# A hybrid decoder step on one core: TensorE's loops over the heads and over the second half of the output projection written as straight code

## Chip, core and metric

One core of a Trainium2 chip runs the whole step as one program. The metric is the device time of an execution in microseconds. Lower is better.

## The reference

528 prompt tokens (16 learned meta tokens ahead of 512) and 64 sample tokens (8 sequences of 8) pass one decoder layer, all in float32. Cut to what matters:

```python
def reference(...):
    h = layer_norm(concatenate([meta, x_prompt]), ln_emb_g, ln_emb_b)     # and x_sample
    rq, rk, rv, rg, sq, sk, sv = split(h @ w_in)                          # 2048 -> 5376
    # head group A: 4 retention heads, dk = dv = 256, chunks of 16, 4 x 128 and the sample
    scores = (q @ k.T) * decay
    out = scores @ v + q_decay * (q @ state)
    state = g ** C * state + (k * k_decay).T @ v
    # head group B: 16 query heads of 64, 2 kv heads, window of 128, a sink for each head
    probs = sink_softmax(q @ k.T / 8, mask, sink); swa = probs @ v
    mixed = concatenate([head_group_norm(out) * silu(rg), swa])
    h = layer_norm(ALPHA * h + mixed @ w_out, ln_mix_g, ln_mix_b)         # 2048 -> 2048
    f = (silu(h @ w_ffn_gate) * (h @ w_ffn_up)) @ w_ffn_down              # hidden size 5632
    return layer_norm(ALPHA * h + f, ln_ffn_g, ln_ffn_b)                  # and the states and caches
```

## The kernel before

Activations lie transposed, features on the partitions and the 592 tokens along the free axis. A large product is made of *blocks* (128 output features) and each block of four *pieces*, q = 0 to 3: a piece is 512 rows of the weights by 128 columns, 256 KB. Each float32 operand is split into a high and a low part, and a product is the sum of high times high, high times low and low times high. So a piece is 4 row tiles x 3 products x 2 halves of the tokens = 24 matmuls of 288 or 296 columns.

Each piece passes four engines. SyncE loads it to `raw`, ScalarE casts it to `wh` (line 1072), VectorE subtracts to get `wl` (line 1476), TensorE multiplies it (`piece`, line 617, for the input projection; `out_piece`, line 643, for the output projection) and counts `piece_used`, which frees `wh` and `wl` of that q for the next block. Semaphores carry running counts. Each engine has its own program, written as a list of calls in `hymba_step_kernel`, and nothing but these counts ties the programs together.

The order of the work:

- The input is normed and turned, and head 0 is computed in straight code: `values_keys_queries(0)` and `prompt(0)`.
- The heads 1 to 3 follow in a loop of three passes on every engine (line 786 on TensorE, 1173 on ScalarE, 1634 on VectorE, 2086 on GpSimd; SyncE's loop at 563 has four). In pass i, `values_keys_queries(i + 1, i)` makes the six blocks of values, keys and queries of head i + 1; between its pieces `sample_step` does what head i still has to do for the sample tokens. Its step 0 is `part_c(h, 4)`, two transposes of head i's last prompt chunk (line 720), behind the first piece. Step 1, `sample_out` (lines 732 and 736), is behind the second piece, and `sample_state` (line 749) behind the fourth and later ones. `prompt(i + 1)` makes the two gate blocks of head i + 1 and, between their eight pieces, the retention of its prompt chunks: `part_a`, `part_b` and `part_c`. The last work of a pass on TensorE is `part_c(h, 3)`, line 720.
- The post-loop code finishes head 3 between the blocks of the window attention, and the window attention runs between these blocks and the output projection's first half (the rows of `w_out` that belong to the retention heads).
- The output projection's second half (the attention rows) is eight groups of four pieces. The first is straight, with `column_sums` behind its first piece. The other seven are a loop on TensorE (line 980), with loops of their own on ScalarE (1312), VectorE (1789) and GpSimd (2197).
- Layer norm, the FFN's gate and up products (`product`, line 1012, straight code on TensorE), the down product (`down`, line 629, in loops) and the last layer norm.

Inside a loop a count to wait for depends on the pass, so it is computed into a register ahead of the wait. `wait_apart` does this where several waits meet at one instruction:

```python
def wait_apart(eng, s, count, met=vec_ready, n=1):
    if isinstance(count, int):
        eng.wait_ge(s, count)
        return
    count = eng.to_reg(count)
    eng.wait_ge(met, n)
    eng.wait_ge(s, count)
```

Of the kernel before, what the change touches and what calls it, by code (L numbers as in the profile page):

```python
# [19 lines left out]
HEADS, DK = 4, 256  # L20
# [14 lines left out]
KT = D // P  # L35
# [119 lines left out]
def hymba_step_kernel(nc, I, O):  # L155
# [10 lines left out]
    with ExitStack() as ctx:  # L166
# [435 lines left out]
        def _(pe):  # L602
# [30 lines left out]
            def out_piece(b, q, use, half, ks=(0, KP)):  # L633

                if ks[0] == 0:
                    pe.wait_ge(piece_lo, b * 4 + (q + 5))
                    if q % 2 == 0:
                        pe.wait_ge(g_free[q // 2], use)
                for k in range(*ks):
                    kk = half * (KT // 2) + q % 2 * KP + k  # L640
                    for w, x, one in ((wh, mh, q % 2 == 0 and k == 0), (wh, ml, False), (wl, mh, False)):
                        for n in range(2):
                            mm = pe.matmul(G[:, q // 2, n, 0:NL], w[:, q, k, :], x[:, kk, M0 + n * NL:M0 + (n + 1) * NL],  # L643
                                           start=one, stop=(q % 2 == 1 and k == KP - 1 and w is wl))
                if ks[1] == KP:
                    mm.then_inc(piece_used, 1)
# [117 lines left out]
            def values_keys_queries(h, last=None):  # L764

                for z in range(1 if last is None else 0, 6):
                    for q in range(SLOTS):
                        piece(h * RET_BLOCKS + z, q, z % 2, h * 4 + (U_IN + z // 2), xh, xl, t0=M0 if z >= 4 else 0)
                        if last is not None:
                            sample_step(last, 4 * z + q)  # L770

            def prompt(h):

                for t in range(8):
                    z = 6 + t // 4
                    piece(h * RET_BLOCKS + z, t % 4, z % 2, h * 4 + (U_IN + 3), xh, xl, t0=M0)
                    if 2 <= t:
                        part_a(h, t - 2)
                    if 3 <= t:
                        part_b(h, t - 3)  # L780
                    if 5 <= t:
                        part_c(h, t - 4)

            values_keys_queries(0)
            prompt(0)
            with pe.Fori(0, HEADS - 1) as i:
                values_keys_queries(i + 1, i)
                prompt(i + 1)

# [179 lines left out]
            def column_sums(x, bank=0):  # L969
                for n in range(2):  # L970
                    mm = pe.matmul(A[:, bank + n, 0:NL], ones[:, :], x[:, n * NL:(n + 1) * NL], start=True, stop=True)
                return mm

            pe.wait_ge(osm_lo, 1)
            for q in range(SLOTS):
                out_piece(B_OUT + KT // 2, q, U_OUT2, 1)
                if q == 0:
                    pe.wait_ge(ones_ready, 3)
                    column_sums(yb[:, 0, :]).then_inc(shift_part, 1)
            with pe.Fori(1, KT // 2) as i:  # L980
                for q in range(SLOTS):
                    out_piece(i + (B_OUT + KT // 2), q, i + U_OUT2, 1)

# [1286 lines left out]
```

## Time and profile before

| | |
|---|---|
| median of 3 runs | 2720.81 us |
| lowest and highest | 2719.97 and 2722.87 us |
| the profiled execution's own time | 2720.7 us |
| its span, first to last instruction | 2719.0 us |
| mean granted clock of TensorE in it | 0.978 |
| TensorE (PE) busy | 2568.9 us, 94% |
| VectorE (DVE) busy | 1521.7 us, 56% |
| ScalarE (ACT) busy | 883.3 us, 32% |
| GpSimd (POOL) busy | 323.9 us, 12% |

The span is that of one execution under the profiler. "PE" is TensorE's matmuls, "PEld" its weight loads, which run beside them. Matmuls are pipelined and their ends are modelled, so that consecutive ones overlap in the rows and it is the distance of their starts that tells the pace. Register and branch instructions are not shown. A wait is put down to what released it; "issue" means that nothing which the profile shows did.

### The profile page before, as it was taken

To read this page: it belongs to the slowest core of one execution; us is meant where nothing else is said; L and a number is where in the kernel's file an instruction comes from. 1 tells how busy PE (TensorE), PEld (TensorE's weight loads), DVE (VectorE), ACT (ScalarE), POOL (GpSimd) and SP (SyncE) were. 2 spreads that over 40 slices of the span, in tenths; PEclk is the share of its full clock that TensorE was granted. 3 is DMA by queue.
4 is the path that set the end of the run, shared out by engine and by line. 5 is a ranking of instruction groups with operands and counts; after the bars stand their busy time and mean duration, and the time that the engine had idled before them with its cause. 6 is when DMAs were issued, how large, how long until landed. Compare 5 with 4: busy or idle time off the path is not lost.

```text
span 2719.0 us, 48241 instructions
## 1 busy us (share of the span) xinstructions
PE 2568.9 (94%) x18737; PEld 2476.8 (91%) x18737; DVE 1521.7 (56%) x2171; ACT 883.3 (32%) x1440; POOL 323.9 (12%) x325
## 2 busy tenths in 40 slices
PE   6999999999999994599999999999999999999995
PEld 5989898988778893599999999999999999999995
DVE  6334343434665456566666666666666544444446
ACT  4222222223443223334343333333333322222222
POOL 5102020202431173000000000000000000000000
PEclk9999999999999996799999999999999999999997
DMA  5323232322122222133333333333333633333332
GB/s 160 90 75 121 72 120 67 123 88 69 54 56 75 68 79 100 62 102 111 102 111 104 109 107 106 109 104 110 103 111 111 202 99 102 116 102 98 102 113 78
DMA packets 326502, 271.55 MB, mean 100 GB/s; under 512 B 11472, under 2 KB 310944, under 8 KB 324912
## 3 DMA queue, kind: packets, MB, share of 16 engines
q1 hardware_dynamic: 309904, 208.70, 25.1%
q0 software_dynamic: 15760, 55.76, 5.9%
q10 hardware_dynamic: 688, 4.85, 0.5%
q8 instruction: 124, 2.03, 0.3%
q14 instruction: 26, 0.21, 0.0%
HBM read 236.69 MB, written 33.03 MB: 99 GB/s over the span
## 4 chain that ended last, share of the span: by engine, by line
PE 89%; DVE 6%; ACT 2%; issue 1%; POOL 1%; DMA 0%; ACTq 0%; DVEq 0%; POOLq 0%
PE G L629 21%; PE G L1012 18%; PE A L1012 18%; PE G L617 18%; PE G L643 7%; PE A L749 1%; ACT lg L1211 1%; PE A L707 1%; PE A L703 1%; PE A L736 1%; POOL xl L2043 0%; DVE yo L2030 0%; PE A L799 0%; DVE yo L2025 0%; PE A L856 0%
## 5 line engine op out<-in xcount | busy, mean ns | idle before, releaser
L1012 PE MATMUL G<-oph,uh 128*128 128x288 f32 x1232 | 372.9, 303 | 68.3 <-DVE ul L1849 63.2
L629 PE MATMUL G<-fh,wh_d 128*128 128x288 f32 x1408 | 415.7, 295 | 0.0
L629 PE MATMUL G<-fl,wh_d 128*128 128x288 f32 x1408 | 415.5, 295 | 0.0
L629 PE MATMUL G<-fh,wl_d 128*128 128x288 f32 x1408 | 413.2, 293 | 0.0
L1476 DVE TENSOR_TENSOR wl<-raw,wh 128x512 fp32r<-128x512 f32 x200 | 163.9, 823 | 420.3 <-ACT wh L1072 420.0
L1012 PE MATMUL G<-opl,uh 128*128 128x288 f32 x1232 | 369.3, 300 | 0.0
L1012 PE MATMUL G<-oph,ul 128*128 128x288 f32 x1232 | 368.2, 299 | 0.0
L1012 PE MATMUL A<-oph,uh 128*128 128x288 f32 x1232 | 366.1, 297 | 0.0
L1012 PE MATMUL A<-opl,uh 128*128 128x288 f32 x1232 | 363.5, 295 | 0.0
L1012 PE MATMUL A<-oph,ul 128*128 128x288 f32 x1232 | 362.2, 294 | 0.0
L617 PE MATMUL G<-xh,wh 128*128 128x288 f32 (+1 forms) x1344 | 304.9, 308 | 5.7 <-issue 4.2
L1849 DVE TENSOR_TENSOR ul<-unit_raw,uh 128x1024 fp32r<-128x1024 f32 x176 | 215.3, 1223 | 166.6 <-ACT uh L1347 166.6
L1012 PEld LDWEIGHTS G<-oph,uh 128*128 128x128 f32 x1232 | 236.7, 192 | 74.0 <-DVE ul L1849 70.6
L1072 ACT CAST wh<-raw 128x512 fp32r<-128x512 f32 x232 | 143.2, 619 | 459.8 <-PE G L617 329.7
L617 PE MATMUL G<-xl,wh 128*128 128x288 f32 (+1 forms) x1344 | 290.5, 298 | 0.0
L617 PE MATMUL G<-xh,wl 128*128 128x288 f32 (+1 forms) x1344 | 289.7, 297 | 0.0
L1979 DVE TENSOR_TENSOR yb<-yb,G 128x576 f32 (+1 forms) x160 | 120.8, 755 | 263.6 <-PE G L629 263.6
L629 PEld LDWEIGHTS G<-fl,wh_d 128*128 128x128 f32 x1408 | 265.5, 189 | 0.0
L629 PEld LDWEIGHTS G<-fh,wl_d 128*128 128x128 f32 x1408 | 264.7, 188 | 0.0
L629 PEld LDWEIGHTS G<-fh,wh_d 128*128 128x128 f32 x1408 | 264.4, 188 | 0.0
L1849 DVE TENSOR_TENSOR ul<-t,uh 128x1024 fp32r<-128x1024 f32 x132 | 160.0, 1225 | 171.1 <-ACT uh L1347 171.1
L617 PEld LDWEIGHTS G<-xh,wh 128*128 128x128 f32 x1344 | 215.9, 189 | 30.4 <-issue 27.3
(272 smaller groups left out, 4681.1 us busy)
## 6 DMA issues: line engine op xcount, KB each, us to landing
unit_raw<-in_w_ffn_gate SPq DMA_DIRECT2D x44, 1024.0 KB, 7.0
unit_raw<-in_w_ffn_up SPq DMA_DIRECT2D x44, 1024.0 KB, 6.9
raw_d<-in_w_ffn_down SPq DMA_DIRECT2D x176, 256.0 KB, 2.7
raw<-in_w_in SPq DMA_DIRECT2D x168, 256.0 KB, 2.9
raw<-in_w_out SPq DMA_DIRECT2D x64, 256.0 KB, 2.7
f_dram<-cu POOLq DMA_DIRECT2D x22, 576.0 KB, 3.2
f_raw<-f_dram POOLq DMA_DIRECT2D x11, 1152.0 KB, 6.5
states<-in_state_ret POOLq DMA_DIRECT2D x32, 256.0 KB, 4.5
```

Of the source, the lines that this page charges most:

```text
L617: mm = pe.matmul(G[:, par, n, 0:nt], w[:, q, k, :], x[:, kk, t0 + n * nt:t0 + (n + 1) * nt], start=one, stop=(kk == KT - 1 and w is wl))
L629: mm = pe.matmul(G[:, q % 2, n, 0:NL], w[:, q, k, :], x[gs][:, k, n * NL:(n + 1) * NL], start=one, stop=(k == KP - 1 and w is wl_d))
L643: mm = pe.matmul(G[:, q // 2, n, 0:NL], w[:, q, k, :], x[:, kk, M0 + n * NL:M0 + (n + 1) * NL], start=one, stop=(q % 2 == 1 and k == KP - ...
L703: pe.matmul(A[0:n, 2, 0:DK], q_rot[:, k, t0:t0 + n], state[:, k, :], start=(k == 0), stop=False)
L707: mm = pe.matmul(A[:, 3, k * DK:(k + 1) * DK], kd[0:n, c % 2, k * P:(k + 1) * P], vt[0:n, c % 2, :], start=True, stop=True)
L736: mm = pe.matmul(A[g * TS // 2:(g + 1) * TS // 2, 2, 0:DK], qm[:, k, g, b * GB:(b + 1) * GB, :].rearrange("p u t -> p (u t)"), states[:, g ...
L749: mm = pe.matmul(A[:, bank, k * DK:(k + 1) * DK], kb[0:TS, b % 2, k * P:(k + 1) * P], vt_s[0:TS, :], start=True, stop=True)
L1012: mm = pe.matmul(out, w[slot][:, k, :], x[:, k, :], start=(one and k == 0 and n == 0), stop=(k == HK - 1 and n == 2), skip_group_check=True)
L1072: act.copy(to[:, q], of[:, q]).then_inc(piece_hi, 1)
L1476: dve.tensor_tensor(to[:, q], of[:, q], f32(high[:, q]), ALU.subtract).then_inc(piece_lo, 1)
L1849: dve.tensor_tensor(ul[slot][:, :, :], src, f32(uh[slot][:, :, :]), ALU.subtract).then_inc(unit_lo, 1)
L1979: return dve.tensor_tensor(y, y, gl(q % 2), ALU.add)
```

## The change

Two of TensorE's loops, `pe.Fori`, become Python loops. The program of the passes is then written out one after the other, with constants for counts, block numbers and head numbers. The other engines' programs stay as they are, and so do TensorE's loops of the down product.

```diff
@@ -783,7 +783,7 @@
 
             values_keys_queries(0)
             prompt(0)
-            with pe.Fori(0, HEADS - 1) as i:
+            for i in range(HEADS - 1):
                 values_keys_queries(i + 1, i)
                 prompt(i + 1)
 
@@ -977,7 +977,7 @@
                 if q == 0:
                     pe.wait_ge(ones_ready, 3)
                     column_sums(yb[:, 0, :]).then_inc(shift_part, 1)
-            with pe.Fori(1, KT // 2) as i:
+            for i in range(1, KT // 2):
                 for q in range(SLOTS):
                     out_piece(i + (B_OUT + KT // 2), q, i + U_OUT2, 1)
 
```

On TensorE, at the end of a pass over the heads (`part_c`'s two transposes on line 720, then the loop's own instructions on line 786; `-` is before, `+` the change, and the waits of an instruction stand behind it):

```order
-L515 REGISTER_ALU [waits out_normed,vec_ready]
-L720 MATMUL A<-ident,yn 128x128 [waits vec_ready,out_kept,scores_decayed]
+L720 MATMUL A<-ident,yn 128x128 [waits out_kept,scores_decayed,out_normed]
 L720 MATMUL A<-ident,yn 128x128
-L786 REGISTER_ALU
-L786 COMPARE_AND_BRANCH
+L617 MATMUL G<-xh,wh 128x296 [waits g_free0,piece_lo]
+L617 MATMUL G<-xh,wh 128x296
+L617 MATMUL G<-xl,wh 128x296 x2
```

The register instruction, the loop's add and its branch are gone, and the next pass's first piece stands right behind the transposes. No matmul has changed its place among the others.

On TensorE, at the start of the first pass and behind its first piece (line 515 is `wait_apart`, lines 608 and 610 are waits of `piece`):

```order
-L786 UNCONDITIONAL_BRANCH
-L786 ISA
-L610 ISA [waits piece_lo]
-L617 MATMUL G<-xh,wh 128x296 [waits g_free0]
+L617 MATMUL G<-xh,wh 128x296 [waits g_free0,piece_lo]
 L617 MATMUL G<-xh,wh 128x296
 L617 MATMUL G<-xl,wh 128x296 x2
```

The entry of the loop goes, and the two waits of the first matmul stand at one instruction.

On TensorE, in the loop of the output projection's second half, at its start:

```order
-L980 UNCONDITIONAL_BRANCH
-L980 ISA
-L638 REGISTER_ALU [waits piece_lo]
-L643 MATMUL G<-mh,wh 128x288 [waits g_free0]
+L643 MATMUL G<-mh,wh 128x288 [waits g_free0,piece_lo]
 L643 MATMUL G<-mh,wh 128x288
 L643 MATMUL G<-ml,wh 128x288 x2
```

Here too the waits and the matmuls stay, and the loop's entry, a register instruction for each piece and the branch back go. The instructions of the four other engines are the same and in the same order.

## Rows read from the trace of the kernel before

**Rows 1.** Busy time of each engine, from the page.
```profile
PE 2568.9 (94%) x18737; PEld 2476.8 (91%) x18737; DVE 1521.7 (56%) x2171; ACT 883.3 (32%) x1440; POOL 323.9 (12%) x325
```

**Rows 2.** TensorE's waits: us in total, times, longest us.
```profile
PE G L1012 <- DVE ul L1849: 63.2, 6, 33.1
...
PE G L617 <- issue: 4.2, 2, 2.2
...
PE G L643 <- DVE ml L1765: 3.5, 1, 3.5
...
PE A L1052 <- issue: 0.5, 1, 0.5
```

**Rows 3.** TensorE's timeline at the first return: start us, us, instruction [idle before].
```profile
295.36 0.38 PE L720 MATMUL A<-ident,yn 128*128 128x128 f32 x2
297.75 0.54 PE L617 MATMUL G<-xh,wh 128*128 128x296 f32 x2 [2.01 <-issue]
...
301.27 0.38 PE L617 MATMUL G<-xh,wh 128*128 128x296 f32 x1
```

**Rows 4.** TensorE's timeline at the second return.
```profile
431.70 0.38 PE L720 MATMUL A<-ident,yn 128*128 128x128 f32 x2
434.26 0.85 PE L617 MATMUL G<-xh,wh 128*128 128x296 f32 x2 [2.18 <-issue]
...
439.26 0.38 PE L617 MATMUL G<-xh,wh 128*128 128x296 f32 x1
```

**Rows 5.** Windows: length, busy PE PEld DVE ACT POOL, PEclk, DMA share, GB/s.
```profile
161.25:297.50 136.25, 134.50 (x937) 124.91 (x935) 56.52 (x99) 37.06 (x67) 23.76 (x25) 1.00 0.32 98
297.60:434.10 136.50, 134.33 (x934) 124.92 (x934) 56.22 (x98) 35.48 (x64) 23.75 (x25) 1.00 0.32 96
434.20:569.80 135.60, 135.53 (x933) 126.36 (x934) 55.20 (x94) 33.90 (x62) 23.78 (x25) 0.99 0.31 95
...
434.26:437.76 3.50, 3.50 (x14) 3.50 (x15) 0.91 (x2) 0.00 (x0) 0.75 (x1) 0.52 0.23 80
```

**Rows 6.** TensorE's timeline where head 0 runs into the loop.
```profile
161.16 0.38 PE L720 MATMUL A<-ident,yn 128*128 128x128 f32 x2
161.29 0.52 PE L617 MATMUL G<-xh,wh 128*128 128x296 f32 x2
...
164.94 0.38 PE L617 MATMUL G<-xh,wh 128*128 128x296 f32 x1
```

**Rows 7.** TensorE's timeline where the loop falls through to the code behind.
```profile
569.70 0.38 PE L720 MATMUL A<-ident,yn 128*128 128x128 f32 x2
569.84 0.52 PE L617 MATMUL G<-xh,wh 128*128 128x296 f32 x2
...
573.48 0.52 PE L617 MATMUL G<-xh,wh 128*128 128x296 f32 x2
```

**Rows 8.** The chain that ended last: straight pieces, then the second half's loop.
```profile
923.01 6.57 PE G L643 x48
...
938.78 98.78 PE G L643 x744
```

**Rows 9.** Instruction queue's packets, MB, share: 301 to 439, 922 to 1041, 1150 to 1600 us.
```profile
q8 instruction: 11, 0.18, 0.6%
...
q8 instruction: 2, 0.03, 0.1%
...
q8 instruction: 27, 0.44, 0.4%
```

**Rows 10.** VectorE's timeline around the first return.
```profile
298.41 0.42 DVE L1569 COPY ret_out<-A 128x256 f32<-128x256 f32 x1
301.98 0.69 DVE L1476 TENSOR_TENSOR wl<-raw,wh 128x512 fp32r<-128x512 f32 x1 [3.15 <-ACT wh L1072]
```

**Rows 11.** ScalarE's timeline around the first return.
```profile
301.33 0.62 ACT L1072 CAST wh<-raw 128x512 fp32r<-128x512 f32 x1 [4.26 <-PE G L617]
```

**Rows 12.** TensorE's timeline: the second block's first piece, pass two.
```profile
316.66 0.54 PE L617 MATMUL G<-xh,wh 128*128 128x296 f32 x2
```

## The prediction

> **What bounds the kernel now.** I read the profile's first page, then TensorE's waits, then the two loops of the change.
>
> TensorE is busy for 94% of the span [rows 1]. Its waits come to little over 100 us in all, most of them on VectorE between the output projection and the FFN [rows 2]. Outside such places the end moves by what TensorE's stream of matmuls moves. One line of the waits bears on this change: two idle times on line 617 whose releaser is "issue", 4.2 us together, so no other engine ended them. The reader is to see that there are two of them, and the loop of the heads (three passes) goes back twice.
>
> Where they lie is in TensorE's timeline. After the last transposes of a pass (L720 at 295.36) the first matmuls of the next start at 297.75, and at the second return the two stand at 431.70 and 434.26 [rows 3, 4]. Three passes hold 937, 934 and 933 matmul records [rows 5], each with its weight load. The second return costs more than its gap: from 434.26 to 437.76 the granted clock was 0.52 [rows 5], near the lower of the two levels (1.2 of 2.4 GHz). TensorE had been idle for 2.18 us before it; after the idle time of 2.01 us at the first return it ran at the full clock. So one of two similar gaps was followed by slow matmuls.
>
> **The change, part by part.** *The heads.* The straight code has, instead of "last L720, register add, compare and branch, first L617", just "last L720, first L617". That transition can be seen in the trace of before, twice: where the first copy of the head (straight) runs into the loop, and where the loop falls through into the code behind it. There L617 starts 0.13 and 0.14 us behind the start of L720, and the second piece's first matmul follows 3.65 and 3.64 us later: 3.78 us from the last L720 to the second piece in both [rows 6, 7]. At the returns the same stretch takes 301.27 - 295.36 = 5.91 us and 439.26 - 431.70 = 7.56 us [rows 3, 4]. The gain is 2.13 + 3.78 = 5.91 us. Of the second term, 7.56 - 5.91 = 1.65 us is what it has over the first: 0.17 us of longer gap (2.56 against 2.39) and 1.48 us of slow matmuls. The template already holds a cost: its first piece takes 3.65 us, at a return 3.52 us, since part_c's transposes behind the first piece come to wait a little for VectorE once the gap no longer hides it. That 0.13 us a return is taken off in the 5.91.
>
> *Register instructions of the heads.* Each wait in the loop has its value computed first, and some waits need an instruction more. They go. I cost that at nothing: over the three passes TensorE was busy for 134.50, 134.33 and 135.53 us [rows 5], and the first two of these windows are 136.25 and 136.50 us long, which leaves 1.75 and 2.17 us idle, the gap at the return and no more. The work that hides them is the queue of matmuls ahead of TensorE. Bounds: nothing, to 0.2 us over the whole loop.
>
> *The output projection's second half.* The same edit, with a body of 96 matmuls. The chain of waits holds 744 matmuls in 98.78 us with nothing between them [rows 8]: 132.8 ns each. Straight pieces of the same kind gave 6.57 us for 48 just before, 136.9 ns with their restart [rows 8]. Six returns lie in the 98.78 us and none of them shows. I take 0; the bounds are 0 to 0.3 us.
>
> *More code.* Straight code must be loaded. The instruction queue took 11 packets in the stretch of the heads' second pass and 2 in the second half's loop [rows 9]. So the long body is loaded again at every pass already, and the straight heads load no more than the loop did; the short body is not. In the FFN's straight code 27 packets served 450 us [rows 9], one per 16.7 us, so the second half, 99 us, comes to some 6 packets, 4 more than now. TensorE shows no wait that issue ended in that FFN stretch: the two on line 617 are all that the waits put down to issue, but for 0.5 us at the last outputs [rows 2]. I take 0 for the 4 packets; the upper bound is under the rivals.
>
> The Trainium skill ("Runtime: NRT & Kernel Launch", section Instruction fetch mechanics) says that a taken branch to code outside the window of loaded pages waits for its page, and gives TensorE room for 2048 instructions. By that room alone a pass of 934 weight loads and 934 matmuls would still fit, and its return would be free; the two gaps and the 11 packets speak against that.
>
> *Who takes over.* With the gap gone, ScalarE and VectorE, which keep their loops, must be back in time. VectorE's last work of the pass began at 298.41 and its first of the next at 301.98; ScalarE's first cast there began at 301.33 [rows 10, 11]. So their own returns are over by then at the latest. What that cast and VectorE's subtraction (ready at 302.67) make is weights for the piece four pieces later, which began at 316.66 [rows 12]. If they came at those same times with TensorE 2.1 us ahead, 316.66 - 2.1 - 302.67 = 11.9 us would be left. Late next are only the 0.13 us of part_c above. GpSimd and SyncE follow counts that TensorE's work releases and shift with it. All later stages start from TensorE's progress, so they move earlier as a whole.
>
> **The sum.** 5.91 + 0 + 0 = 5.9 us. The profiled execution took 2720.7 us (span 2719.0 and 1.7 us around it), the median of the runs is 2720.81, a difference of 0.1. The forecast is 2720.8 - 5.9 = **2714.9 us**, 0.22% less. About 0.2% (5.4 us) is what a measurement of this kernel can tell from no change, so this size is just over it.
>
> **The rivals.**
> *No slow matmuls in the median run.* Had the second gap been without them, the gain is 5.91 - 1.48 = 4.43 us: 2716.4 us, within 0.2%. For it: the first gap was without. Against: the profiled execution, which had them, is the median to 0.1 us.
> *Slow matmuls behind both.* 5.91 + 1.48 = 7.39 us: 2713.4 us. The runs of before span 2.9 us, so single executions may differ by such events; the trace shows only one. The skill ("TensorE: Matmul & The Clock Gate", Part 1) says that the number of slow matmuls varies from run to run of one kernel, which would keep both of these cases open.
> *The gap becomes another wait.* Some engine with a loop of its own returns late and TensorE waits for it, or the time is given back later: 2719 to 2721 us. Against it: entry and exit of the loop [rows 6, 7] run without such a wait. But there the other engines enter or leave their loops, they do not return.
> *Only the branch is saved.* The skill ("Advanced Engine Details and Errata", Control Flow Timing) gives a branch about 0.05 us and a compare and branch 0.11 us. By that, eight returns would give some 1.3 us; the rows price two of them at 4.4 us without the clock. As a mechanism of this kernel: the gap would have to be a wait that stays, at 2720 us; it shares the chance of the case above.
> *Slower: code loading stalls TensorE.* The price is the wait at a return, 2.1 to 2.3 us a packet (3.78 us with slow matmuls). If the 4 packets more of the second half stalled so, and as many again in the heads, where reading straight on now competes with 95 to 98 GB/s of data [rows 5], 8 x 2.3 = 18 us would be lost against 5.9 gained: 2733 us. It decides from three stalled packets on (3 x 2.1 = 6.3). Against it: straight code ran before, between and behind the loops without one.
>
> **How the numbers follow.** Forecast (5 to 6.5 us gained) 0.45; slow matmuls behind both returns 0.17; behind neither 0.27; nothing gained 0.07; slower 0.04. The bound of 5.4 us cuts the forecast's own case above its lower edge: I give 0.38 of its 0.45 to faster. Faster: 0.38 + 0.17 = 0.55. Same: 0.07 + 0.27 + 0.07 = 0.41. Slower 0.04. The range takes in both clock cases, 2713.4 to 2716.4, widened by about 1 us for the spread of the runs: 2712.5 to 2717.6. Nothing gained, slower and some of the tails lie outside.
>
> **What would show it.** In the profile after: no issue wait on line 617; three passes of 134.2 us from first L617 to first L617; about 3.8 us from each last L720 to the second piece, at the full clock; the second half again 12.7 us for 96 matmuls; its instruction packets up from 2 to about 6; the wait for VectorE ahead of the FFN still 63 us. Wrong would be a wait in the first pieces of a pass on VectorE or ScalarE, any issue wait within the straight code, or a stage behind the heads that grew by what the heads lost.

## The result and the profile after

The changed kernel took 2714.76 us (median of 10 runs, 2710.61 to 2715.94), the kernel before 2720.4 us beside it (10 runs, 2718.39 to 2723.59). The ratio is 0.9975 with a 95% interval of 0.9965 to 0.9985: faster, by 0.25%. The ratio is one of means: 2713.8 against 2720.65 us, 6.9 us less. The medians lie 5.6 us apart. The forecast was 2714.9 us, 5.9 us less.

The span of the profiled execution is 2713.1 us against 2719.0. Here are TensorE's waits of the changed kernel (engine, line, what for: us in total, times, longest us), which answer to [rows 2].

```profile
PE G L1012 <- DVE ul L1849: 65.7, 6, 33.3
...
PE G L643 <- DVE ml L1765: 3.5, 1, 3.5
...
PE G L617 <- POOL xl L2043: 1.5, 2, 1.3
...
PE A L1052 <- issue: 0.5, 1, 0.5
```

The issue wait on line 617 is gone; what is left on that line lies ahead of the heads. The rest of the list is as it was, but for 2.5 us more ahead of the FFN. TensorE's timeline where the passes meet shows what stands in the gap's place (start us, us, instruction). First the place of [rows 3], then that of [rows 4]:

```profile
296.24 0.38 PE L720 MATMUL A<-ident,yn 128*128 128x128 f32 x2
296.38 0.52 PE L617 MATMUL G<-xh,wh 128*128 128x296 f32 x2
...
300.02 0.38 PE L617 MATMUL G<-xh,wh 128*128 128x296 f32 x1
...
430.45 0.38 PE L720 MATMUL A<-ident,yn 128*128 128x128 f32 x2
430.59 0.52 PE L617 MATMUL G<-xh,wh 128*128 128x296 f32 x2
...
434.23 0.38 PE L617 MATMUL G<-xh,wh 128*128 128x296 f32 x1
```

From the last L720 to the second piece it is 3.78 us in both, where it was 5.91 and 7.56 us. The windows of the three passes, from first L617 to first L617 (length, busy time of PE, PEld, DVE, ACT, POOL, then clock, DMA share, GB/s), answer to [rows 5]:

```profile
162.16:296.38 134.22, 134.22 (x938) 124.88 (x936) 56.01 (x97) 35.49 (x65) 23.76 (x25) 1.00 0.32 98
296.38:430.59 134.21, 134.21 (x937) 124.86 (x936) 56.05 (x97) 35.48 (x65) 23.76 (x25) 1.00 0.32 97
430.59:564.75 134.16, 134.16 (x937) 124.80 (x936) 56.06 (x97) 35.48 (x65) 23.78 (x25) 1.00 0.32 98
```

TensorE is busy for the whole of each window and at the full clock. How the other engines meet the earlier start shows in ScalarE's and VectorE's timelines at the first place, ScalarE's row first; they answer to [rows 10, 11]:

```profile
299.94 0.62 ACT L1072 CAST wh<-raw 128x512 fp32r<-128x512 f32 x1 [2.00 <-PE G L617]
```

```profile
299.29 0.41 DVE L1569 COPY ret_out<-A 128x256 f32<-128x256 f32 x1
300.60 0.69 DVE L1476 TENSOR_TENSOR wl<-raw,wh 128x512 fp32r<-128x512 f32 x1 [0.89 <-ACT wh L1072]
```

VectorE starts 1.31 us after its last work of the pass, as soon as ScalarE's cast is done, where it took 3.57 us before. ScalarE's first cast waited for TensorE in both traces, and VectorE's first subtraction for that cast, not for their own loops. The second half's matmuls in the chain that ended last, beside [rows 8]:

```profile
927.73 6.13 PE G L643 x24
...
934.86 98.79 PE G L643 x744
```

The 744 matmuls take 98.79 us against 98.78: writing out that loop moved nothing. The piece ahead of them took 6.13 us where the same piece took 4.69 us in the trace of before, more of its matmuls being slow. So the total has parts that lie outside the two loops of the change. By the starts in the chains, stage by stage, after against before: +0.88 us ahead of the heads, -5.97 us from head 0's to head 3's `sample_out`, +1.17 us to the second half's loop, -1.99 us from its end to the down product (the layer norm and the FFN's first pieces, where TensorE waits and starts again slow), and nothing else above 0.01 us. They sum to -5.9 us, because the parts outside the heads happen to cancel in this pair of profiles.

### The profile page after: what moved, and what is told of

Read it like the earlier page. It is cut to its first block, busy times and chain, and to the rows that moved or that the text cites. A ratio compares the mean times of both kernels' runs of the same rounds, so it can differ in the third digit from the quotient of the medians.

```text
span 2713.1 us, 47909 instructions
## 1 busy us (share of the span) xinstructions
PE 2564.8 (95%) x18737; PEld 2473.2 (91%) x18737; DVE 1521.6 (56%) x2171; ACT 883.6 (33%) x1440; POOL 324.4 (12%) x325
## 4 chain that ended last, share of the span: by engine, by line
PE 89%; DVE 6%; ACT 3%; issue 1%; POOL 1%; DMA 0%; DVEq 0%; ACTq 0%
PE G L629 21%; PE G L1012 18%; PE A L1012 18%; PE G L617 18%; PE G L643 7%; PE A L749 1%; ACT lg L1211 1%; PE A L707 1%; PE A L703 1%; PE A L736 1%; POOL xl L2043 0%; DVE small L1497 0%; DVE yo L2030 0%; PE A L799 0%; DVE yo L2025 0%
## 5 line engine op out<-in xcount | busy, mean ns | idle before, releaser
L617 PE MATMUL G<-xh,wh 128*128 128x288 f32 (+1 forms) x1344 | 304.6, 308 | 1.5 <-POOL xl L2043 1.5
L617 PE MATMUL G<-xl,wh 128*128 128x288 f32 (+1 forms) x1344 | 290.2, 297 | 0.0
L617 PE MATMUL G<-xh,wl 128*128 128x288 f32 (+1 forms) x1344 | 289.3, 296 | 0.0
L1072 ACT CAST wh_d<-raw_d 128x512 fp32r<-128x512 f32 x176 | 109.0, 621 | 413.8 <-PE G L629 413.8
```

What stands on the lines that cost most here:

```text
L617: mm = pe.matmul(G[:, par, n, 0:nt], w[:, q, k, :], x[:, kk, t0 + n * nt:t0 + (n + 1) * nt], start=one, stop=(kk == KT - 1 and w is wl))
L1072: act.copy(to[:, q], of[:, q]).then_inc(piece_hi, 1)
```

## Experiments

In the tables below, *heads* is the time from the start of head 0's `sample_out` (line 736) to the start of head 3's, by the chain of waits. It spans the three passes and both returns.

**The changed kernel again.** No edit.

> The changed kernel once more, for a second profile and more times. Theory (two returns of the heads' loop each cost TensorE 2.1 to 2.3 us, and one of them about 1.5 us of slow matmuls besides): 4.4 to 7.4 us under the kernel before, ratio 0.9973 to 0.9984; in the profile no issue wait on line 617. Since 3 of 10 runs of it took 2710.7 and 7 took about 2715, this profile may fall in either group; if it is the short one, the difference of 4 us must show at a place outside the heads and the second half, as a shorter or missing stretch of slow matmuls. Rival (the gain is scatter): ratio 0.999 to 1.000.

Ratio 0.9970 (0.9959 to 0.9982): the gain is confirmed, and it came out a little larger than the expected 0.9973 to 0.9984. Span of the profile 2709.0 us, 4.1 us below the first profile, and heads 402.66 us against 402.58. The 4 us lie elsewhere: 0.4 ahead of the heads, 2.4 between heads and second half, 0.4 in it, 0.9 in layer norm and FFN. Between heads and second half the trace of the first profile has slow matmuls in two places, 260 and 356 us behind head 3's `sample_out`; this one has them only in the second, and for a shorter time (pairs of 0.68 us over 1.9 against 6.1 us).

**The heads alone.** The first hunk of the change only.

```diff
-            with pe.Fori(0, HEADS - 1) as i:
+            for i in range(HEADS - 1):
```

> Only the heads' loop is written out, the output projection's second half keeps its loop. Theory: all of the gain is here, ratio 0.9973 to 0.9984 as with both, the two issue waits gone. Rival (the second half's loop costs too, hidden in the pace of its matmuls): less gain than both_again by 0.5 us or more, and 744 matmuls of line 643 in more than both_again's time.

Ratio 0.9969 (0.9957 to 0.9981), as with both, and again just under the expected range. The 744 matmuls of line 643 took 98.39 us here with the loop and 98.39 us without it in both_again. The four `sample_out` in its chain, and below them the four of the kernel before:

```profile
169.75 3.58 PE A L736 x32
...
303.97 3.58 PE A L736 x32
...
438.19 3.58 PE A L736 x32
...
572.41 3.58 PE A L736 x32
```

```profile
169.01 3.58 PE A L736 x32
...
305.35 3.58 PE A L736 x32
...
443.35 3.58 PE A L736 x32
...
577.56 3.58 PE A L736 x32
```

Heads 402.66 us, 134.22 a pass. Before, the two passes behind a return took 136.34 and 138.00 us, and the one without a return 134.21. All of the gain that can be placed is here.

**The second half alone.** The second hunk only.

```diff
-            with pe.Fori(1, KT // 2) as i:
+            for i in range(1, KT // 2):
```

> Only the output projection's second half is written out, the heads keep their loop. Theory: nothing gained, ratio 0.9995 to 1.0005, the two issue waits of about 2 us stay on line 617 and the 744 matmuls of line 643 take 98.8 us as before; instruction packets in that stretch go from 2 to about 6. Rival (eight returns of 0.16 us): 1 us less; rival (code loading stalls): an issue wait on line 643 and up to 9 us more.

Ratio 1.0001 (0.9991 to 1.0010). TensorE's waits, the chain and the instruction queue in the second half's stretch (926 to 1041 us), one row of each:

```profile
PE G L617 <- issue: 4.5, 2, 2.4
```

```profile
938.59 98.79 PE G L643 x744
```

```profile
q8 instruction: 6, 0.10, 0.4%
```

The reader is to see three things: the two issue waits stay; the 744 matmuls take the same time; and the packets have risen from 2 to 6 without a wait. Heads were 407.36 us here with gaps of 2.41 and 2.08 us, and no slow matmuls behind either.

**Three loops of one pass.**

```diff
-            with pe.Fori(0, HEADS - 1) as i:
-                values_keys_queries(i + 1, i)
-                prompt(i + 1)
+            for n in range(HEADS - 1):
+                with pe.Fori(n, n + 1) as i:
+                    values_keys_queries(i + 1, i)
+                    prompt(i + 1)
```

> The heads' loop becomes three loops of one pass each, one behind the other. Each still has its entry (a register set, a branch to the next instruction) and its end (register add, compare and branch, not taken), but nothing jumps back, and the counts are constants. Theory (the jump back to code that is no longer loaded costs the 2 us): no issue wait on line 617 between the passes, ratio as in both_again to 0.0005. Rival (the loop's own instructions, branch and compare, or the emptying of TensorE's queue at a branch cost it): gaps of about 2 us between the passes remain, ratio 0.9995 to 1.0005. Small loop costs of 0.1 to 0.2 us a branch would show as a first L617 more than 0.3 us behind the start of the last L720.

Ratio 0.9969 (0.9958 to 0.9981), heads 402.65 us. TensorE's timeline between its first two passes:

```profile
296.97 0.38 PE L720 MATMUL A<-ident,yn 128*128 128x128 f32 x2
297.11 0.52 PE L617 MATMUL G<-xh,wh 128*128 128x296 f32 x2
```

Between these two rows stand a register add, a compare and branch that falls through, a register set and a branch to the next instruction, and they cost nothing that shows (0.14 us, as in straight code). What cost 2 us was the jump back, not the loop's instructions. The counts became constants here, so this run does not speak of the register instructions. For them stands the looped pass that holds no return: from the third to the fourth `sample_out` it is 134.21 us in before and 134.22 us in heads_only.

**The kernel before again.** No edit.

> The kernel before once more, for a second profile. Theory: two issue waits of 2.0 to 2.3 us on line 617 again; how many of the two are followed by slow matmuls may differ (none, one or both). If slow matmuls follow neither, the price of a return is 2.1 to 2.3 us; if both, 3.8 us. Ratio 1.000 within 0.0008.

Ratio 1.0000 (0.9991 to 1.0009). TensorE's timeline at the first return:

```profile
296.47 0.38 PE L720 MATMUL A<-ident,yn 128*128 128x128 f32 x2
298.98 0.54 PE L617 MATMUL G<-xh,wh 128*128 128x296 f32 x2 [2.13 <-issue]
299.35 0.66 PE L617 MATMUL G<-xl,wh 128*128 128x296 f32 x2
```

The gaps are 2.13 and 2.04 us, and this time it is the first that slow matmuls follow (a pair takes 0.66 us in its row, where it takes 0.43 us at the full clock), not the second. Heads 408.58 us.

**A body of 768 matmuls, and one of 1536, in the down product.** The first is the edit of the inner loops alone; the second adds the edit of the outer loop.

```diff
-                with pe.Fori(0, DN) as r:
+                for r in range(DN):
                     down(g * DN + (r + B_FFN), gs, (g * DN + r) * 2 + U_FFN)
...
-            with pe.Fori(0, DOWN_LOOPS) as i:
-                downs(i * 2 + 1, 1)
-                downs(i * 2 + 2, 0)
+            with pe.Fori(0, DOWN_LOOPS // 2) as i:
+                for n in range(2):
+                    downs(i * 4 + (2 * n + 1), 1)
+                    downs(i * 4 + (2 * n + 2), 0)
```

> Before, but the inner loops of the down product are written out, so that its outer loop has a body of 768 matmuls (with their weight loads and the loop's waits about 1600 instructions) and goes back three times. Theory (a return costs its code load only where the body is longer than what stays loaded, and at the heads a pass of about 2000 instructions does not stay): either no gap, if 1600 instructions stay loaded, or three gaps of about 2 us and 6 to 11 us more. I expect no gap: ratio 1.000. Rival (every jump back over more than the 96-matmul body costs): three issue waits of 2 us on line 629, ratio 1.002 to 1.004.

> Before, but the down product's outer loop has a body of 1536 matmuls (about 3200 instructions) and goes back once. Theory: the body does not stay loaded, so one issue wait of about 2 us on line 629 appears, and about 1.5 us of slow matmuls may follow it; ratio 1.0007 to 1.0014. Rival (the heads' gap has to do with what is waited for there, not with the length of the body): no issue wait on line 629, ratio 1.000.

With 768 the kernel is slower, ratio 1.0028 (1.0018 to 1.0037), against what I expected. With 1536 the ratio is 1.0004 (0.9994 to 1.0013), which can't be told from no change (I had expected 1.0007 to 1.0014), but the trace tells. The chain of body_768 through the down product:

```profile
2122.54 152.02 PE G L629 x1152
...
2276.28 101.76 PE G L629 x768
...
2379.88 2.65 PE G L629 x18
2382.53 0.13 issue
2382.66 99.24 PE G L629 x750
2481.91 1.49 issue
2483.39 2.64 PE G L629 x18
2486.03 0.43 issue
2486.46 168.91 PE G L629 x1278
```

The breaks stand after 1152, 768 and 768 matmuls: at the three returns (384 of the first 1152 come ahead of the loop). They are 1.71, 1.83 and 1.49 us long, and twice a second stall of 0.13 and 0.43 us follows 18 matmuls on. From the first matmul to the first output (line 1052) the stage takes 532.83 us, 7.2 us more than in before, which is what the ratio says (0.28% is 7.6 us). That is 2.4 us a return: the idle break is not the whole price, since the matmuls beside each break also take longer than in an unbroken stream. In body_1536 the stage takes 527.88 us, 2.2 us more for its one return, with a break of 1.7 us. The granted clock was 1.00 behind all four returns, so no slow matmuls followed. In the list of waits two of the three returns are put down otherwise, in body_768 first and in body_1536 below it:

```profile
PE G L629 <- DVE wl_d L1476: 3.6, 2, 1.9
PE G L629 <- issue: 1.9, 2, 1.5
```

```profile
PE G L629 <- DVE wl_d L1477: 1.7, 1, 1.7
```

That is the case of a releaser that only happened to end last. VectorE's subtraction made `wl_d` in the place that TensorE had just left, for a piece that is due only after three others; and the kernel with the same VectorE program and TensorE in straight code, next, has no wait there at all.

The instruction queue tells the same. Between 2120 and 2640 us it took, in before and in body_768:

```profile
q8 instruction: 7, 0.11, 0.1%
```

```profile
q8 instruction: 38, 0.62, 0.5%
```

In body_1536 it is 32 packets, as many as straight code of the same length takes (31, in the next run). So a long body is loaded anew at every pass.

**TensorE without a loop.** The change, and in `downs`, its outer loop and the last group's loop `range` for `pe.Fori`.

```diff
-            with pe.Fori(0, DOWN_LOOPS) as i:
+            for i in range(DOWN_LOOPS):
...
-            with pe.Fori(0, DN) as r:
+            for r in range(DN):
                 down(r + (B_LAST - DN), 1, r * 2 + (U_LAST - 2 * DN))
```

> The change, and the down product's loops written out as well: TensorE has no loop left. Theory: bodies of 96 matmuls stay loaded and cost nothing, so this equals both_again to 0.0005, 131.9 ns a matmul of line 629 in either. Rival (loading straight code under this stretch's 114 GB/s of data stalls TensorE): issue waits on line 629, each 2 us, ratio 1.000 or more. Rival (the small loops do cost): up to 1 us less than the change.

Ratio 0.9974 (0.9964 to 0.9984), as the change. The down product takes 525.67 us, as in before, with 31 instruction packets between 2120 and 2640 us where before had 7. First the chain, then the queue:

```profile
2109.72 525.67 PE G L629 x3984
```

```profile
q8 instruction: 31, 0.51, 0.4%
```

Loading straight code beside 113 GB/s of data cost nothing here, and the loops of 96 matmuls cost nothing either.

**Lengths in between.** Two kernels, each with one edit in the down product and one in the second half. Of the first:

```diff
                 wait_apart(pe, f_lo, g * KP + KP)
+                if gs:
+                    for r in range(DN):
+                        down(g * DN + (r + B_FFN), gs, (g * DN + r) * 2 + U_FFN)
+                    return
                 with pe.Fori(0, DN) as r:
...
-            with pe.Fori(1, KT // 2) as i:
-                for q in range(SLOTS):
-                    out_piece(i + (B_OUT + KT // 2), q, i + U_OUT2, 1)
+            for q in range(SLOTS):
+                out_piece(1 + (B_OUT + KT // 2), q, 1 + U_OUT2, 1)
+            with pe.Fori(0, 2) as n:
+                for m in range(3):
+                    for q in range(SLOTS):
+                        out_piece(n * 3 + (m + 2 + B_OUT + KT // 2), q, n * 3 + (m + 2 + U_OUT2), 1)
```

The second kernel also writes out two of the other inner loop's four passes, and its second half has `pe.Fori(0, 3)` around two groups.

> Before, with other lengths of body: in the down product's outer loop one of the two inner loops is written out, so that the outer return goes back over the code of 480 matmuls (about 1010 instructions) three times; in the output projection's second half a body of 288 matmuls (about 600 instructions) goes back once. body_768 (about 1600 instructions) paid 1.5 to 1.8 us a return, the 96-matmul bodies and the outer loop of 192 matmuls (about 400) pay nothing. Theory A (TensorE keeps only the last few blocks of code, about 512 instructions): four gaps, 1.5 to 2.4 us each. Theory B (it keeps about 1000 or more): no gap at either, line 629 from its first matmul to the last outputs 525.7 us, the second half 98.8 us.

> As bodies_480_and_288, with an outer return over the code of 672 matmuls (about 1410 instructions) three times, and a second half with a body of 192 matmuls (about 400 instructions) that goes back twice. The second half should show nothing by either theory (98.8 us). Theory B with a limit between 1410 and 1600: no gap in the down product. Otherwise three gaps of 1.5 to 1.8 us and 5 to 7 us more there.

Both have single times only (2723.58 and 2719.91 us), which say nothing; the stages do. The down product in the two chains:

```profile
2122.80 525.67 PE G L629 x3984
```

```profile
2119.10 525.67 PE G L629 x3984
```

No gap in either, and 98.78 us for the second half in both. The queue took 9 and 10 packets between 2120 and 2640 us, so the bodies were not loaded again at each pass. So in the down product a return over about 1410 instructions was free and one over about 1600 was not. (These counts are estimates: a matmul counts as two, its weight load and itself, to which come the waits, register instructions and branches of the program as built.)

**All engines straight in the heads.** The change, and in the heads `range` for the loops of ScalarE, VectorE, GpSimd and SyncE, as here for VectorE:

```diff
-            with dve.Fori(0, HEADS - 1) as i, c.loop(i, HEADS - 1, PER_HEAD):
+            for i in range(HEADS - 1):
                 values_keys_queries(i + 1, i)
```

> The change, and the heads' loops of ScalarE, VectorE, GpSimd and SyncE written out as well. Theory (in the changed kernel their returns are hidden behind TensorE's pieces): nothing gained, the four passes' sample_out still 402.6 us from the first to the fourth (134.2 us a pass), ratio as both_again to 0.0005. Rival (the gap partly became waits for engines that return late): up to 0.13 us a pass less at part_c and a shorter pass, 402.2 us or less in all.

Ratio 0.9974 (0.9963 to 0.9984), heads 402.63 us. From the last L720 (295.87) to the second piece (299.65) it is again 3.78 us, so even the 0.13 us that `part_c` waits has nothing to do with their returns.

## The thirteen profiles side by side

From each chain: the heads; TensorE's two issue waits on line 617; the heads less 402.65 us and less these waits; from head 3's `sample_out` to the second half's 744 matmuls; from their end to the down product. All in us.

| | heads | issue | left | to second half | to down |
|---|---|---|---|---|---|
| before | 408.55 | 4.2 | 1.7 | 361.22 | 1082.35 |
| before_again | 408.58 | 4.2 | 1.7 | 361.69 | 1082.54 |
| second_half_only | 407.36 | 4.5 | 0.2 | 361.85 | 1079.29 |
| bodies_480_and_288 | 408.64 | 4.2 | 1.8 | 362.72 | 1082.32 |
| bodies_672_and_192 | 409.19 | 4.8 | 1.7 | 361.75 | 1079.10 |
| body_1536 | 407.89 | 5.0 | 0.2 | 361.45 | 1079.12 |
| body_768 | 408.65 | 4.3 | 1.7 | 364.09 | 1080.29 |
| after | 402.58 | none | | 362.39 | 1080.36 |
| both_again | 402.66 | none | | 360.01 | 1079.43 |
| heads_only | 402.66 | none | | 360.03 | 1079.69 |
| three_one_pass_loops | 402.65 | none | | 361.60 | 1079.26 |
| all_straight | 402.65 | none | | 360.02 | 1079.16 |
| heads_all_engines | 402.63 | none | | 360.11 | 1079.48 |

The column "left" has two values, 0.2 and about 1.7 us: slow matmuls behind neither return, or behind one. Slow matmuls were behind one return in five of seven profiles, and behind both in none.

## Why the prediction was right, and where it was off

**The price of a return.** The forecast took the difference between return and fall-through, 2.13 us and 3.78 us, from one profile. The straight heads take 402.6 us in six profiles of six, 134.2 a pass as forecast, and the looped ones 407.4 to 409.2 us, in the mean 408.4. The gain in the heads is 5.8 us in the mean, 4.7 to 6.6 us by profile. A return without slow matmuls cost 2.1 to 2.8 us in these profiles, so the forecast's 2.13 and 2.30 us stand at the lower end.

**Slow matmuls as the swing of the forecast.** The case without them has happened (second_half_only, body_1536: 4.7 and 5.2 us), the case with one as well, the case with two has not. The forecast's case was the commonest, as it was given; "two", given 0.17, was not seen. One reason given for it does not hold up: that the profiled execution lay at the median. before_again and before each had one slow stretch behind a return and took 2722.3 and 2720.7 us, and executions of the kernel before spread over 2717.2 to 2726.5 us with slow stretches elsewhere too, so a total says little about what stood behind a return.

**The register instructions and the second half at nothing.** Confirmed: 98.78 against 98.79 us, and second_half_only at 1.0001.

**Code loading.** The second half's packets went from 2 to 6, as estimated, without a wait. Over the whole kernel, though, the change loads as much as before, 123 packets against 124: in the stretch of the heads' second pass it is 8 where it was 11 [rows 9], and from 170 to 570 us 22 where it was 27. The forecast had seen that the long body is loaded again at every pass; that the straight heads would load less, it had not. The three one-pass loops, whose returns are gone, also have 22 there, and second_half_only, whose returns remain, has 27. The rival of stalled packets is ruled out by all_straight: 31 packets, no wait.

**Who takes over.** Nobody, as forecast; the bound that I used (ready at 302.67) was loose. The rival "another wait" is ruled out by heads_all_engines.

**Only the branch.** three_one_pass_loops rules it out: the branches themselves cost nothing that shows.

**What was mis-sized** is the total, though it fell on the forecast. That the time came out within 0.2 us of it is partly luck: the kernel before had a median of 2720.4 us beside the change and of 2721.6 to 2722.2 us in the later comparisons, and the changed kernel's ten runs lie in two groups, three at 2710.6 to 2710.7 and seven at 2714.6 to 2715.9 us. The 5.91 us hold for the heads; the runs show a little more. The means over all runs of a straight version are 2713.2 to 2714.0 us (six versions, 6 to 10 runs), of before_again and second_half_only 2721.5 and 2721.2 us (11 runs each): some 7.7 us, 2 more than the heads' term. In the table the straight versions are also shorter by 1.4 us to the second half and by 1.1 us to the down product, in the mean, by fewer or shorter slow stretches behind waits that both kernels have. On the way to the second half there are two places, 52 and 260 us behind head 3's `sample_out`, where slow matmuls come in some profiles and not in others. Four of the six straight profiles have neither and take 360.0 to 360.1 us; all seven looped ones have at least one. That this follows from the change, through where those waits fall, was not shown: with six and seven profiles it may be scatter. It stays open.

## What to carry to other kernels

Look in TensorE's waits for "issue" at a loop's first line, once per return: here it marked a body too long to stay loaded. Such a wait can be put down to another engine, as in body_768, so look also for breaks once per return in the chain, and for instruction packets that come again at every pass. And the place where the loop falls through, or is entered, shows without any experiment what its removal gives. Write out such a loop, or keep its body short; loops with short bodies can stay, as they cost nothing here. Unrolling a short body part of the way is harmless below the limit (480 and 672 matmuls had no gap) and the bad choice beyond it: the body of 768 matmuls made this kernel 0.28% slower, where fully looped and fully straight code took the same time in that stage.

## What the hardware showed that I had not expected

A return costs by the length of the code that it jumps back over. In the down product it was nothing up to about 1410 instructions, and 2.4 and 2.2 us over about 1600 and 3200, of which 1.5 to 1.8 us are the idle break. In the heads, over about 2000, it was 2.1 to 2.8 us without slow matmuls, with idle breaks of 2.0 to 2.7 us. In the down product a body twice as long cost no more a return. The Trainium skill ("Runtime: NRT & Kernel Launch", section Instruction fetch mechanics) has room for 2048 instructions on TensorE and says that a taken branch out of the loaded window waits for its page. The traces agree with the wait; the limit that the runs show is lower, between about 1410 and 1600. A second stall, of 0.13 and 0.43 us, followed 18 matmuls behind two of the three returns of body_768.

Whether slow matmuls (the lower clock) follow a gap was not a matter of its length in this range: none behind 2.66 us in body_1536 or 2.41 us in second_half_only, some behind 2.13 us in before_again. They cost 1.5 us each time in the heads, and the four returns in the down product had none behind them. Stretches of this kind behind other waits also make up most of the 4 us between the two profiles of the changed kernel.
